# The end of a decoder layer: the last down-projection products, the sum of squares and the closing multiply and add

## What was changed

The last two chunks of the second half are no longer done one after the other over all tiles: for each tile, both chunks are done before the next tile. Sums of squares by ones are put between the tiles: after the fifth tile, four products of 32 columns of ones each, written to four partition ranges (column positions) of bank 4, and four more after the seventh. ScalarE copies that bank, scaled by 1/32, to `rms`, and three full-width products into bank 5 close the sum. GpSimd adds squares of the first half alone. In the closing arithmetic, `rB` is also copied to PSUM bank 6 by ScalarE; VectorE reads it there from its second pair on, and writes its product to PSUM (`t2`) from where the addition reads it. VectorE takes six pairs in place of five, GpSimd two in place of three and starts them after the copy. The order of the stores is another.

```diff
@@ -47,7 +47,7 @@
 N_IN, N_OUTA, N_OUTB, N_GU, N_DOWN = G_IN * 4, G_OUT * 2, G_OUT * 2, G_FF * 8, 2 * FT
 CHUNKS = N_IN + N_OUTA + N_OUTB + N_GU + N_DOWN
 SUMS = MT // 2
-OUT_V = 5
+OUT_V = 6
 STEPS = N_IN + N_OUTA
 N_ATT = STEPS
 B_OUTB = STEPS
@@ -381,6 +381,7 @@
         down_v = sem("down_v")
         out_ready = [sem(f"out_ready{c}") for c in range(MT // 2)]
         ysq2_ready = sem("ysq2_ready")
+        quarters_ready, part_ready, rP_ready = sem("quarters_ready"), sem("part_ready"), sem("rP_ready")
         yg_ready, sqx_ready = sem("yg_ready"), sem("sqx_ready")
         stored, other_stored = sem("stored"), sem("other_stored")
         dve_line, act_line, pool_line = sem("dve_line"), sem("act_line"), sem("pool_line")
@@ -430,7 +431,7 @@
                 for j in range(4):
                     load(chunk(B_DOWN, i, 4, j), d["w_down"][i * 4 + j])
 
-            for jj in (0, 1, 5, 2, 3, 6, 4, 7):
+            for jj in (0, 1, 6, 2, 3, 4, 7, 5):
                 sp.wait_ge(out_ready[jj], 1)
                 sp.dma_start(d["out_y"][:, 2 * jj:2 * jj + 2], yT[:, 2 * jj:2 * jj + 2]).then_inc(stored, 16)
             sp.wait_ge(stored, 16 * (MT // 2))
@@ -665,8 +666,14 @@
                     else:
                         act.wait_ge(weights_used, B_DOWN + FT * (half + 1))
                     nc.scalar.activation(ysq[:, 8 * half + m], ps[:, (m + 4) % 8, 0:TOK], ACT.Square).then_inc(ysq2_ready, 1)
+                    if half == 1 and m == 6:
+                        act.wait_ge(quarters_ready, 1)
+                        nc.scalar.activation(rms[:], ps[:, 4, 0:TOK], ACT.Copy, scale=1.0 / 32).then_inc(part_ready, 1)
             act.wait_ge(sum_ready, 4)
-            nc.scalar.activation(rms[:], ps[:, 4, 0:TOK], ACT.Sqrt, bias=eps[:], scale=1.0 / D_MODEL).then_inc(norm_a, 1)
+            nc.scalar.activation(rms[:], ps[:, 5, 0:TOK], ACT.Sqrt, bias=eps[:], scale=1.0 / D_MODEL).then_inc(norm_a, 1)
+            act.wait_ge(rB_ready, 3)
+            act.wait_ge(down_v, MT)
+            nc.scalar.copy(ps[:, 6, 0:TOK], rB[:]).then_inc(rP_ready, 1)
 
         @block.vector
         def _(dve):
@@ -987,8 +994,11 @@
             dve.wait_ge(down_v, MT)
             for jj in range(OUT_V):
                 y2, x2 = yT[:, 2 * jj:2 * jj + 2], xT[:, 2 * jj:2 * jj + 2]
-                line.step(V.tensor_tensor(y2, y2, wide(rB[:]), ALU.mult))
-                V.tensor_tensor(y2, y2, x2, ALU.add).then_inc(out_ready[jj], 1)
+                t2 = ps[:, 2 * (jj % 2):2 * (jj % 2) + 2, 0:TOK]
+                if jj == 1:
+                    dve.wait_ge(rP_ready, 1)
+                line.step(V.tensor_tensor(t2, y2, wide(ps[:, 6, 0:TOK] if jj else rB[:]), ALU.mult))
+                V.tensor_tensor(y2, t2, x2, ALU.add).then_inc(out_ready[jj], 1)
 
         @block.gpsimd
         def _(pool):
@@ -1121,13 +1131,12 @@
             G.dma_start(d["out_conv"], co[:]).then_inc(other_stored, 16)
             pool.wait_ge(gl_ready, G_FF)
             clear_squares()
-            for k in range(MT // 2 - 3):
+            for k in range(MT // 4):
                 pool.wait_ge(ysq2_ready, 2 * k + 2)
                 pool.wait_ge(ysq_used, SUMS + 1 + k)
                 G.tensor_tensor(sqa[:], sqa[:], ysq[:, 2 * k:2 * k + 2], ALU.add).then_inc(ysq_used, 1)
 
-            pool.wait_ge(rB_ready, 3)
-            pool.wait_ge(down_v, MT)
+            pool.wait_ge(rP_ready, 1)
             for jj in range(OUT_V, MT // 2):
                 y2, x2 = yT[:, 2 * jj:2 * jj + 2], xT[:, 2 * jj:2 * jj + 2]
                 line.step(G.tensor_tensor(y2, y2, rB[:].unsqueeze(1).to_broadcast([P, 2, TOK]), ALU.mult))
@@ -1413,17 +1422,38 @@
                         down(chunk(base + 4, i, 4, j), i * 4 + (4 + j), False, False, half)
                 if half == 0:
                     pe.wait_ge(gl_ready, G_FF)
-                for j in range(4):
+                for j in range(4 if half == 0 else 2):
                     down(chunk(base, FT // 4 - 1, 4, j), FT - 4 + j, False, j == 3, half)
 
-            pe.wait_ge(ysq_used, SUMS + 1 + 5)
-            pe.wait_ge(down_v, MT // 2 + 1)
-            for k in range(2):
-                nc.tensor.matmul(ps[:, 4, 0:TOK], ones[:], sqa[:, k], start=k == 0, stop=False)
-            for j in range(MT - 6, MT):
-                pe.wait_ge(ysq2_ready, j + 1)
-                ins = nc.tensor.matmul(ps[:, 4, 0:TOK], ones[:], ysq[:, j], start=False, stop=j == MT - 1)
-            ins.then_inc(sum_ready, 1)
+            ends = [chunk(B_DOWN + FT, FT // 4 - 1, 4, j) for j in (2, 3)]
+            pe.wait_ge(lo_ready, ends[1][0] + 1)
+            for m in range(8):
+                for j, (n, slot, _) in enumerate(ends):
+                    kt = FT - 2 + j
+                    ins = mm3(ps[:, (m + 4) % 8, 0:TOK], (slot, P * m), gh[:, kt], gl[:, kt], False, j == 1)
+                    if m == 7:
+                        ins.then_inc(weights_used, 1)
+                if m < 7:
+                    ins.then_inc(down_done, 1)
+                if m == 4:
+                    pe.wait_ge(ysq_used, SUMS + 1 + MT // 4)
+                    pe.wait_ge(down_v, MT // 2 + 1)
+                    pe.wait_ge(ysq2_ready, MT // 2 + 2)
+                    for k, x in enumerate((sqa[:, 0], sqa[:, 1], ysq[:, 8], ysq[:, 9])):
+                        nc.tensor.matmul(ps[32 * k:32 * k + 32, 4, 0:TOK], ones[:, 0:32], x, start=True, stop=False)
+                if m == 6:
+                    pe.wait_ge(ysq2_ready, MT - 2)
+                    for k in range(4):
+                        ins = nc.tensor.matmul(ps[32 * k:32 * k + 32, 4, 0:TOK], ones[:, 0:32], ysq[:, 10 + k],
+                                               start=False, stop=True)
+                    ins.then_inc(quarters_ready, 1)
+            pe.wait_ge(down_v, MT // 2 + 2)
+            pe.wait_ge(ysq2_ready, MT - 1)
+            nc.tensor.matmul(ps[:, 5, 0:TOK], ones[:], ysq[:, MT - 2], start=True, stop=False)
+            pe.wait_ge(part_ready, 1)
+            nc.tensor.matmul(ps[:, 5, 0:TOK], ones[:], rms[:], start=False, stop=False)
+            pe.wait_ge(ysq2_ready, MT)
+            nc.tensor.matmul(ps[:, 5, 0:TOK], ones[:], ysq[:, MT - 1], start=False, stop=True).then_inc(sum_ready, 1)
```

## What the kernel has to compute

```python
def _rms_norm(x, g):
    xf = x.astype(jnp.float32)
    y = xf * lax.rsqrt(jnp.mean(xf * xf, axis=-1, keepdims=True) + EPS)
    return (y * g.astype(jnp.float32)).astype(x.dtype)
...
    y = (jax.nn.gelu(c, approximate=True) * up) @ w_down
    x = x + _rms_norm(y, g_post_ffn).astype(dt)
```

## The kernel as it stood

| | |
|---|---|
| time, median of 3 runs | 1264.31 us (1263.22 to 1268.85) |
| time of the profiled execution | 1263.09 us |
| its span in the trace | 1261.3 us |
| TensorE busy | 1199.3 us (95%) |
| VectorE busy | 692.2 us (55%) |
| ScalarE busy | 551.5 us (44%) |
| GpSimd busy | 118.9 us (9%) |
| share of the chain that ended last | PE 91%, DVE 4%, issue 2%, ACT 1% |

### Its profile

How to read it: one execution, slowest core, us unless ns; L and a number is a source line. 1 busy time by engine, 2 the same in 40 slices (tenths; PEclk the granted TensorE clock), 3 DMA queues, 4 the chain that set the end, 5 groups by cost and what they waited for, 6 DMA issues and landing times.

```text
span 1261.3 us, 25424 instructions
## 1 busy us (share of the span) xinstructions
PE 1199.3 (95%) x9927; PEld 1164.3 (92%) x9927; DVE 692.2 (55%) x972; ACT 551.5 (44%) x852; POOL 118.9 (9%) x167
## 2 busy tenths in 40 slices
PE   5999999899898979999999999999999999999994
PEld 4988889788798979999999999999999999999993
DVE  6644544456455577665566566566566444454445
ACT  5344344455443565444444444444444433343331
POOL 3111111100000200101001001001001000020003
PEclk9999999999899989999999999999999999999997
DMA  8866776443224534655555555554555656555541
GB/s 297 310 209 242 243 238 201 157 119 101 80 89 138 179 116 144 208 165 184 184 167 182 183 177 172 183 178 171 183 186 178 199 182 182 176 179 181 182 133 69
DMA packets 59040, 222.20 MB, mean 176 GB/s; under 512 B 7016, under 2 KB 7216, under 8 KB 56880
## 3 DMA queue, kind: packets, MB, share of 16 engines
q1 hardware_dynamic: 54720, 196.58, 47.9%
q0 software_dynamic: 4272, 24.94, 5.8%
HBM read 216.45 MB, written 5.00 MB: 176 GB/s over the span
## 4 chain that ended last, share of the span: by engine, by line
PE 91%; DVE 4%; issue 2%; ACT 1%; POOL 0%; DMA 0%; SPq 0%; DVEq 0%; ACTq 0%; POOLq 0%
PE ps L1146 28%; PE ps L1147 27%; PE ps L1148 27%; PE ps L1216 1%; DVE hl L875 1%; PE ps L1215 1%; PE ps L1300 1%; PE ps L1224 1%; PE ps L1281 1%; PE ps L1242 1%; PE ps L1243 1%; DVE yT L990 1%; DVE yT L991 1%; PE ps L1241 0%; PE ps L1270 0%
## 5 line engine op out<-in xcount | busy, mean ns | idle before, releaser
L1146 PE MATMUL ps<-hh,wh 128*128 128x264 f32 x2080 | 600.1, 289 | 19.9 <-DVE wl L680 14.2
L1148 PE MATMUL ps<-hh,wl 128*128 128x264 f32 x2080 | 593.1, 285 | 0.0
L1147 PE MATMUL ps<-hl,wh 128*128 128x264 f32 x1952 | 557.8, 286 | 0.0
L680 DVE TENSOR_TENSOR wl<-raw,wh 128x1024 fp32r<-128x1024 f32 x364 | 439.6, 1225 | 187.9 <-ACT wh L448 187.8
L448 ACT CAST wh<-raw 128x1024 fp32r<-128x1024 f32 x364 | 375.7, 1045 | 294.9 <-PE ps L1148 282.2
L1146 PEld LDWEIGHTS ps<-hh,wh 128*128 128x128 f32 x2080 | 394.0, 189 | 33.8 <-issue 17.9
L1148 PEld LDWEIGHTS ps<-hh,wl 128*128 128x128 f32 x2080 | 393.1, 189 | 0.0
L1147 PEld LDWEIGHTS ps<-hl,wh 128*128 128x128 f32 x1952 | 369.0, 189 | 0.1
L1147 PE MATMUL ps<-gl,wh 128*128 (+1 forms) x704 | 200.4, 285 | 0.0
L1146 PE MATMUL ps<-gh,wh 128*128 (+1 forms) x704 | 199.9, 284 | 0.0
L1148 PE MATMUL ps<-gh,wl 128*128 (+1 forms) x704 | 199.5, 283 | 0.0
(11 more groups left out here) (224 smaller groups left out, 931.7 us busy)
## 6 DMA issues: line engine op xcount, KB each, us to landing
raw<-in_w_gate SPq DMA_DIRECT2D x88, 512.0 KB, 3.6
raw<-in_w_up SPq DMA_DIRECT2D x88, 512.0 KB, 4.6
raw<-in_w_down SPq DMA_DIRECT2D x88, 512.0 KB, 3.6
raw<-in_w_in SPq DMA_DIRECT2D x68, 512.0 KB, 4.3
raw<-in_w_out SPq DMA_DIRECT2D x32, 512.0 KB, 3.5
Kt<-in_kb POOLq DMA_DIRECT2D x8, 1284.0 KB, 7.0
Vk<-in_vb POOLq DMA_DIRECT2D x8, 1024.0 KB, 6.7
xT<-in_x SPq DMA_DIRECT2D x4, 528.0 KB, 6.5
```

Of the source, the lines that this page charges most:

```text
L680: V.tensor_tensor(wl[:, slot], raw[:, slot], wh[:, slot].bitcast(F32), ALU.subtract).then_inc(lo_ready, 1)
L1146: nc.tensor.matmul(out, a, x, start=start, stop=False)
L1147: nc.tensor.matmul(out, a, xl, start=False, stop=False)
L1148: return nc.tensor.matmul(out, b, x, start=False, stop=stop)
```

## Expected

Bound first by TensorE, then, after the last weight, by a serial chain of sum, root, reciprocal and closing arithmetic. Sums gain 0.7 us and arithmetic 4.3, together 5.0: 1264.3 becomes 1259.4 us, range 1257.8 to 1262.0.

## Measured

New time over old: 0.9966, so close to no change.

| | before | after |
|---|---|---|
| median, 19 runs each | 1266.58 us | 1261.99 us |
| lowest to highest | 1262.06 to 1269.24 | 1256.10 to 1264.25 |
| profiled execution / its span | 1263.09 / 1261.3 | 1262.77 / 1260.9 |

The ratio of after to before is 0.9966, 95% interval 0.9954 to 0.9978: faster by 4.3 us, between 2.8 and 5.8. In two later sets of 15 and 17 runs its median was 1267.89 and 1264.81 us, so the level of one and the same kernel moves by 3.1 us from set to set.

The account below looks back on a forecast made before the run.

Parts of the forecast that it names:

- The mechanism: Closing arithmetic: with one operand in PSUM, no slowing of VectorE beside GpSimd; 13.1 us becomes 8.8, a gain of 4.3.
- the starting level: Whole kernel before the change: taken as 1264.3 us, from which the forecast subtracted its gain of 5.0 us.
- the way behind the last addition: From the last addition to the end of the span: claimed to keep its 3.2 us.
- one closing operation: VectorE's closing arithmetic: each of twelve operations takes 0.735 us with the gap, 8.8 us in all.
- The sums: TensorE around the last products: 1.3 us behind them plus 1.5 for two column-position sets, 2.9 against 3.6, gain 0.7.
- engines that still slow one another: Closing arithmetic: GpSimd's four operations stretch to 6.9 us, the arithmetic gains only 0.3, giving 1263.4 us; no separate chance.
- The strongest way to a slower kernel: Column-position products do not overlap, 16 records take 6.2 us instead of 1.5, and engines still contend: 1268 us; no separate chance.

## Review

### Why the prediction missed, and where it was right

The forecast was a gain of 5.0 us, from 1264.3 to 1259.4 us. Measured were 1266.58 us before and 1261.99 after: 2.6 us above the forecast, at the upper edge of its range. The ratio of 0.9966 is a gain of 4.3 us (2.8 to 5.8). The mechanism was forecast rightly; the starting level, one term that was put at nothing and one that was too large were not.

**The main cause** of the gain is the closing multiply and add, and in it the place of the operands. Beside GpSimd, VectorE's operations with two operands in SBUF took about 1.7 us in place of 0.71; with one operand in PSUM all take 0.70 to 0.72. Ten operations in 13.12 us became twelve in 8.27, a gain of 4.85 us. With both operands back in SBUF and all else as changed the stretch was 12.42 us, so 4.15 us of the gain are due to PSUM, and 0.70 to giving GpSimd two pairs of tiles in place of three. With GpSimd idle and all operands in SBUF sixteen operations took 10.99. The forecast named the mechanism and gave it, split included, 4.3 us.

The trace shows the pattern: a VectorE operation with two SBUF inputs that overlaps one of GpSimd ends 0.55 to 0.58 us after GpSimd's. The Trainium skill, page "SBUF — State Buffer", section "Who interferes with whom", says that a VectorE instruction with two SBUF inputs contends with a GpSimd instruction that reads SBUF, and one with at most one SBUF input, outside the two-port modes, does not; by that rule only the product should wait when the reciprocal alone is put back into SBUF, and the trace agrees: products 1.07 us, additions 0.71.

**The step that put the time off: the starting level.** The forecast subtracted its gain from 1264.3 us, the median of three runs. In the set of 19 runs that the changed kernel is compared with, the median is 1266.58, 2.3 of the 2.6 us. Two other sets of the kernel before had 1267.89 (15 runs) and 1264.81 (17 runs), so the level itself moves by 3.1 us, more than half of the forecast gain. The other 0.3 us are the gain: the medians are 4.6 us apart, the forecast had 4.9 from 1264.31.

**The step that was wrong: the way behind the last addition.** The forecast said that the last addition keeps its 3.2 us to the end of the span, so it put this term at no change; the way fell to 2.46 us. Before, the last store but one was that of VectorE's last pair, and a pair of GpSimd that had long been done was stored behind it; the changed order stores the late pair last. With just the last two stores of the changed kernel exchanged, the way was 3.16 us, so 0.7 us belong to the order, which the diff showed and the forecast passed over.

**The term that was mis-sized: one closing operation.** The forecast charged 0.735 us for each of the twelve, from the gap behind the first product. An addition is not waited for, so the next product starts 0.63 us after it began, and the mean step is 0.69: 8.3 us and not 8.8. These last two errors made the forecast gain too small, so they did not make the time come out high.

**The sums** came out as forecast: 2.22 us less behind the last product, 1.58 us for the two sets of column sums, 0.64 net against 0.7 (the rounded terms in the forecast, 1.3 and 1.5, make 2.8; its 2.9 holds before rounding). The new sums with the old arithmetic shortened the end by 0.6 us.

**The ways to a smaller gain** that the forecast named did not come. For engines that still slow one another it left the arithmetic a gain of 0.3 us; with both operands in SBUF it was 0.7. Its kernel of 1263.4 us should read 1263.3, as 0.7 and 0.3 off 1264.3. The strongest way to a slower kernel was that the column sums would not overlap, at 0.39 us for each record; eight records of a set took 0.58 us of the chain and not 8 x 0.39.

**What stays open.** From the last cast of the feed-forward part to the end of the span the changed kernel is 6.2 us shorter in the trace (0.64 sums, 4.85 arithmetic, 0.75 behind it), and the measured gain, 4.3 us (2.8 to 5.8), is smaller. The traces differ outside this end only before 500 us, in unchanged work: 1.3 us of the changed kernel's lateness there came at full clock, by 65 us, and 4.3 more by 298 us, where its granted clock fell twice and that of before did not. The new arithmetic and store order with the sums of before, whose end is 5.5 us shorter, gained 6.5 us (4.6 to 8.5); the changed kernel with two stores exchanged, whose end is also 5.5 us shorter, gained 4.0 (2.3 to 5.9). One lies above its trace and one below. Neither the clock nor the early transfers were varied by themselves, so whether the new end costs a microsecond or two earlier in the kernel, or the early stage only fell out less well in those runs, is not shown. That the early stage can do this without any edit near it is: with all pairs on VectorE and everything ahead of them as before, the last cast began 3.8 us later than in the kernel before.

### What to carry to other kernels

Where VectorE and GpSimd share elementwise work on SBUF, compare the duration of one VectorE operation alone and beside GpSimd; if it grows from 0.71 to 1.7 us, put one input of each into PSUM once the banks are free, or leave GpSimd out altogether, which won 2.8 us of the end here with an edit of two lines, 0.7 of it by the order of the stores. Issue the store of the result that is ready last as the last, since a finished one behind it cost 0.7 us. A gain of a few microseconds on a kernel whose early stage moves by as much from run to run is read from a mark behind that stage, and three runs are too few for its base; even sets of 15 to 19 runs of one kernel had medians 3.1 us apart.

### What the hardware showed that was not expected

- The level of the time moves with a part that nobody touched: over eight profiled kernels the last cast to `gh` began between 982.2 and 989.6 us, while the end behind it agrees with the sum of the edits' measured terms to within 0.1 us (277.5, 276.9, 275.5, 274.7, 272.8, 272.0 twice, 271.3).
- The wait between VectorE and GpSimd goes both ways. In the changed kernel GpSimd's multiply takes 1.30 to 1.41 us and its addition 1.30; in the kernel before, where the two engines take turns, 1.76 to 1.82 and 1.64.
- Going from full-width products to a set of four column positions and back costs 0.2 us beside the set's own 0.58: the first full-width record behind it lasts 0.39 us in place of 0.28, and the next starts 0.23 us later in place of 0.12.
